# Row-block order for the memory keys, with the first chunk and memory rows in halves

**Trace summary.** One profiled execution on the slowest core, in us unless ns is written; L12 is line 12 of the kernel. 1 busy time (PEld: TensorE's weight loads), 2 busy tenths in 40 slices (PEclk: granted clock), 3 DMA queues, 4 the chain that ended last, 5 costly groups with the idle time before them and its releaser, 6 DMA issues.

```text
span 1325.9 us, 27603 instructions
## 1 busy us (share of the span) xinstructions
PE 1319.6 (100%) x10156; PEld 1294.4 (98%) x10156; DVE 854.1 (64%) x1313; ACT 632.8 (48%) x921; POOL 113.7 (9%) x163
## 2 busy tenths in 40 slices
PE   9999999999999999999999999999999999999999
PEld 8999999989999999999999999999999999999999
DVE  7768888775666578656554666564656655556664
ACT  7765666688444466434332443333434333344332
POOL 0021001210523112000001000001000001000000
PEclk9999999999999999999999999999999999999999
DMA  9985445755847855765548645447654546754554
GB/s 382 327 249 183 149 146 184 218 168 191 317 156 209 298 179 191 285 206 165 168 161 316 205 157 175 161 165 281 234 173 157 174 159 249 274 160 156 175 166 159
DMA packets 77693, 272.74 MB, mean 206 GB/s; under 512 B 8604, under 2 KB 17644, under 8 KB 75952
## 3 DMA queue, kind: packets, MB, share of 16 engines
q1 hardware_dynamic: 59184, 215.51, 48.0%
q0 software_dynamic: 18304, 56.31, 12.9%
q10 hardware_dynamic: 144, 0.09, 0.0%
HBM read 259.12 MB, written 13.77 MB: 206 GB/s over the span
## 4 chain that ended last, share of the span: by engine, by line
PE 92%; DVE 3%; DMA 2%; ACT 2%; issue 1%; SPq 0%; DVEq 0%; ACTq 0%
PE g L552 87%; PE m L552 4%; DMA raw<-in_stream 2%; DVE wlo L1551 1%; ACT arena L1056 1%; DVE b_lo L1537 0%; ACT whi L1074 0%; DVE arena L1534 0%; DMA arena<-in_memT 0%; DVE arena L1537 0%; PE m L757 0%; PE m L812 0%; PE m L786 0%; DVE a_lo L1537 0%; ACT b_hi L1056 0%
## 5 line engine op out<-in xcount | busy, mean ns | idle before, releaser
L1551 DVE TENSOR_TENSOR wlo<-raw,whi 128x1024 fp32r<-128x1024 f32 x388 | 475.2, 1235 | 304.9 <-ACT whi L1074 288.3
L1074 ACT ACTIVATE whi<-raw 128x1024 fp32r<-128x1024 f32 x388 | 408.7, 1060 | 458.4 <-PE g L552 403.3
L552 PE MATMUL g<-a_hi,whi 128*128 128x288 f32 x1632 | 350.6, 297 | 0.0
L552 PE MATMUL g<-a_lo,whi 128*128 128x288 f32 x1632 | 347.2, 295 | 0.0
L552 PE MATMUL g<-a_hi,wlo 128*128 128x288 f32 x1632 | 346.3, 295 | 0.0
L552 PE MATMUL g<-b_lo,whi 128*128 128x288 f32 x1344 | 288.3, 295 | 0.0
L552 PE MATMUL g<-b_hi,whi 128*128 128x288 f32 x1344 | 288.2, 295 | 0.0
L552 PE MATMUL g<-b_hi,wlo 128*128 128x288 f32 x1344 | 287.0, 295 | 0.0
L552 PEld LDWEIGHTS g<-a_hi,whi 128*128 128x128 f32 x1632 | 260.4, 188 | 4.3 <-issue 3.4
L552 PEld LDWEIGHTS g<-a_lo,whi 128*128 128x128 f32 x1632 | 262.3, 188 | 0.0
L552 PEld LDWEIGHTS g<-a_hi,wlo 128*128 128x128 f32 x1632 | 260.6, 188 | 0.0
(11 more groups left out here) (193 smaller groups left out, 747.3 us busy)
## 6 DMA issues: line engine op xcount, KB each, us to landing
raw<-in_stream SPq DMA_DIRECT2D x388, 512.0 KB, 3.6
arena<-v_scratch POOLq DMA_DIRECT2D x8, 2048.0 KB, 12.5
arena<-in_state_C POOLq DMA_DIRECT2D x16, 512.0 KB, 8.9
arena<-in_kdT POOLq DMA_DIRECT2D x8, 512.0 KB, 9.8
arena<-in_cache_mem_v POOLq DMA_DIRECT2D x8, 512.0 KB, 9.4
out_s_C<-arena POOLq DMA_DIRECT2D x8, 512.0 KB, 4.1
arena<-in_xT SPq DMA_DIRECT2D x4, 576.0 KB, 8.8
arena<-in_memT SPq DMA_DIRECT2D x4, 512.0 KB, 7.1
```

What stands on the lines that cost most here:

```text
L552: return pe.matmul(out, lhsT, rhs, start=start, stop=stop, skip_group_check=True)
L1074: act.activation(whi[:, s], raw[:, s], ACT.Copy).then_inc(sem["hi_done"], 1)
L1551: dve.tensor_tensor(wlo[:, s], raw[:, s], f32(whi[:, s]), SUB).then_inc(sem["chunk_split"], 1)
```

**Timings so far.**

| | us |
|---|---|
| median of 3 runs | 1327.61 (1327.0 to 1327.8) |
| the profiled execution's own time | 1327.67 |
| span of that execution's trace | 1325.9 |
| PE busy in the span | 1319.6 |
| DVE busy | 854.1 |
| ACT busy | 632.8 |

**Computes.**

```python
def memory_kv(mem, norm_mem, wk, wv, k_norm):
    B = mem.shape[0]
    mn = rms_norm(mem, norm_mem)
    k = rms_norm((mn @ wk).reshape(B, N_MEM, X_HEADS, X_HD), k_norm)
    v = (mn @ wv).reshape(B, N_MEM, X_HEADS, X_HD)
    return k, v
...
    h = rms_norm(x, p['norm_mix'])
    proj = h @ p['w_in']
```

**Modification.** The weights of the memory keys are sent by row blocks: both column groups of rows 0 to 511 first, then of the next 512 rows, and so on, so that the four accumulators stay open until chunks 6 and 7; VectorE copies the first two out in its step 6, ahead of the next split, and the others in step 7. The first chunk and the first four row tiles of memory are loaded in halves; `half_chunks` multiplies chunk 0 one row tile after the other. The later memory and x loads move to other places between the chunks, the preparation of memory rows and x rows and the squares of x to other chunks, and one warm-up matmul goes. The loads of cached values and of the first two biases on GpSimd's queue are sent after the new keys and values are stored. The memory values (`mv`) use `first_chunk`, which waits for `whi` first and for `wlo` after eight matmuls.

```diff
-WARM = 6
+WARM = 5
...
     every = range(0, D, CK * P)
-    out = tiles(w["wk_x"][0], every, range(0, XW, CW))
+    out = []
+    for r in every:
+        out += tiles(w["wk_x"][0], (r,), range(0, XW, CW))
...
-            for b in range(4):
-                chunk(b, ins["stream"][b], None)
+            def mem_load(b):
                 load(memT[:, CK * b:CK * b + CK, :], ins["memT"][:, CK * b:CK * b + CK, :], sem["mem_in"][b])
+
+            def x_load(b):
+                load(xT[:, CK * b:CK * b + CK, :], ins["xT"][:, CK * b:CK * b + CK, :], sem["x_in"][b])
+
+            for k in (0, 2):
+                load(raw[:, 0, k:k + 2, :].rearrange("p a b -> p (a b)"), ins["stream"][0][:, CW * k:CW * k + 2 * CW],
+                     sem["raw_half"] if k == 0 else sem["raw_ready"][0])
+                load(memT[:, k:k + 2, :], ins["memT"][:, k:k + 2, :], sem["mem_in"][2 * k])
+            chunk(1, ins["stream"][1], None)
+            chunk(2, ins["stream"][2], None)
+            mem_load(1)
+            chunk(3, ins["stream"][3], None)
+            mem_load(2)
             for b in range(4):
                 chunk(b, ins["stream"][RING + b], b + 1)
-                load(xT[:, CK * b:CK * b + CK, :], ins["xT"][:, CK * b:CK * b + CK, :], sem["x_in"][b])
+                if b == 0:
+                    mem_load(3)
+                else:
+                    x_load(b - 1)
                 if b == 1:
                     load(wg_raw[:, :], ins["gates"], sem["wg_in"])
+            x_load(3)
...
-                    load(memtok[:, j - 6, :], ins["mem_prompt"][0, (j - 6) * P:(j - 5) * P, :], sem["mtok_in"][j - 6])
+                    load(memtok[:, j - 6, :], ins["mem_prompt"][0, (j - 6) * P:(j - 5) * P, :], sem["mtok_in"][0])
...
-        for kt in range(12, KT):
-            beside[0].append(("mem_prep", kt))
+        for kt in range(8, KT):
+            beside[kt // 2 - 4].append(("mem_prep", kt))
         for kt in range(KT):
-            beside[2 + kt // 2].append(("x_prep", kt))
+            beside[4 + (kt + 1) // 3].append(("x_prep", kt))
         beside[7].append(("gate_weights",))
         for j in range(3):
-            beside[10 + j].append(("x_squares", j))
+            beside[9 + j].append(("x_squares", j))
...
+            def half_chunks():
+
+                for k in range(CK):
+                    if k == 0:
+                        pe.wait_ge(sem["act_once"], before["half_hi"] + 1)
+                    elif k == 2:
+                        pe.wait_ge(sem["hi_done"], 1)
+                    pe.wait_ge(sem["mem_hi"], k + 1)
+                    for j in range(2):
+                        mm(G[j][:, 0:CW], act_hi[1][:, k, j * P:(j + 1) * P], whi[:, 0, k, :], k == 0, False)
+                    if k == 0:
+                        pe.wait_ge(sem["dve_once"], before["half_lo"] + 1)
+                    elif k == 2:
+                        pe.wait_ge(sem["chunk_split"], 1)
+                    for j in range(2):
+                        mm(G[j][:, 0:CW], act_hi[1][:, k, j * P:(j + 1) * P], wlo[:, 0, k, :], False, False)
+                    pe.wait_ge(sem["mem_lo"], k + 1)
+                    for j in range(2):
+                        m = mm(G[j][:, 0:CW], act_lo[1][:, k, j * P:(j + 1) * P], whi[:, 0, k, :], False, False)
+                m.then_inc(sem["chunk_used"], 1)
...
-                if g <= KVA:
-                    first_chunk(c, 2 * g, 1 if g < KVA else 0, c % 4 == 0, c % 4 == 3, g < KVA, CK * (c % 4), each)
+                if c == 0:
+                    half_chunks()
+                elif g < KVA:
+                    first_chunk(c, 2 * (c % 2), 1, c < 2, c >= 6, True, CK * (c // 2), ("mem_hi", "mem_lo"))
+                elif g == KVA:
+                    first_chunk(c, 2 * g, 0, c % 4 == 0, c % 4 == 3, False, CK * (c % 4), each)
...
-                chunk(CH_MV + n, TL_MV + 2 * (n // 4), 1, n % 4 == 0, n % 4 == 3, True, kt0=CK * (n % 4))
+                first_chunk(CH_MV + n, TL_MV + 2 * (n // 4), 1, n % 4 == 0, n % 4 == 3, True, CK * (n % 4), None)
...
-            for c in range(RING - 1):
+            act.wait_ge(sem["raw_half"], 16)
+            A(whi[:, 0, 0:2], raw[:, 0, 0:2]).then_inc(sem["act_once"], 1)
+            act.wait_ge(sem["act_once"], now("half_hi"))
+            act.wait_ge(sem["par_in"], 16)
+            for kt in range(2):
+                mem_prep(kt)
+            act.wait_ge(sem["raw_ready"][0], 16)
+            A(whi[:, 0, 2:4], raw[:, 0, 2:4]).then_inc(sem["hi_done"], 1)
+            for kt in range(2, 4):
+                mem_prep(kt)
+            for c in range(1, RING - 1):
                 split(c)
-                if c == 0:
-                    act.wait_ge(sem["par_in"], 16)
-                for kt in range(CK * c, CK * c + CK):
+                for kt in range(2 + 2 * c, 4 + 2 * c):
...
+            dve.wait_ge(sem["act_once"], before["half_hi"] + 1)
+            tt(wlo[:, 0, 0:2], raw[:, 0, 0:2], f32(whi[:, 0, 0:2]), SUB).then_inc(sem["dve_once"], 1)
+            dve.wait_ge(sem["dve_once"], now("half_lo"))
+            for kt in range(2):
+                mem_prep(kt)
+            dve.wait_ge(sem["hi_done"], 1)
+            tt(wlo[:, 0, 2:4], raw[:, 0, 2:4], f32(whi[:, 0, 2:4]), SUB).then_inc(sem["chunk_split"], 1)
+            for kt in range(2, 4):
+                mem_prep(kt)
+            for c in range(1, RING - 1):
                 split(c)
-                for kt in range(CK * c, CK * c + CK):
+                for kt in range(2 + 2 * c, 4 + 2 * c):
...
-                split(c + RING - 1)
+                if c != 4 * KVA - 2:
+                    split(c + RING - 1)
...
-                if c % 4 == 3 and c // 4 != KVA or c == 4 * KVA + 4:
-                    q = c // 4 if c % 4 == 3 else KVA
+                if c % 4 == 3 and c // 4 not in (0, KVA) or c in (4 * KVA - 2, 4 * KVA + 4):
+                    q = c // 4 if c % 4 == 3 else KVA if c > 4 * KVA else 0
                     for j in range(2):
                         if j == 0:
                             dve.wait_ge(sem["tile0_done"], q + 1)
                         else:
-                            dve.wait_ge(sem["chunk_used"], 4 * q + 4)
+                            dve.wait_ge(sem["chunk_used"], 4 * q + 4 if q else 4 * KVA - 1)
...
+                if c == 4 * KVA - 2:
+                    split(c + RING - 1)
+                    for what in beside[c]:
...
-            move(vcache, ins["cache_swa_v"][0].rearrange("b w k d -> w b (k d)"), sem["swa_cache"])
...
-            bias_load(0)
-            bias_load(1)
             pool.wait_ge(sem["act_once"], before["ktok_out"] + 2)
...
+            move(vcache, ins["cache_swa_v"][0].rearrange("b w k d -> w b (k d)"), sem["swa_cache"])
+            bias_load(0)
+            bias_load(1)
             pool.wait_ge(sem["dve_once"], before["memk_ready"] + 8)
```

More of the change, by code:

```diff
@@ L205 @@
 conv_sig conv_y conv_y0 cp_dma cp_out cst_in par_in dve_once dve_step expo_ready ffn_hi ffn_lo h_fin hi_done
-kd_in km_in kw_ready c_out ms_sum rows_scr_out emx_out m_cp m_num m_hT m_hi m_kT m_lo num_act num_dve
+kd_in km_in kw_ready c_out ms_sum rows_scr_out raw_half m_cp m_num m_hT m_hi m_kT m_lo num_act num_dve
 m_root m_s r_ready hn_ready h_ss n0_in qin_ready mem_hi mem_lo memkv_out mix_hi mix_lo o_gate pe_once pm_ready pn_out
@@ L212 @@
 """
-SLOT_SIGNALS = dict(x_back=2, raw_ready=4, c_in=4, bt_in=2, rb_in=2, vdec_in=2, mv_in=4, mem_in=4, x_in=4, mtok_in=2, xtok_in=3)
+SLOT_SIGNALS = dict(x_back=2, raw_ready=4, c_in=4, bt_in=2, rb_in=2, vdec_in=2, mv_in=4, mem_in=5, x_in=4, mtok_in=1, xtok_in=3)
 ONCE = dict(
@@ L218 @@
                  xdp_T=1, xdv_mm=2, xdo_T=1),
-    act_once=dict(x_ssq=3, rstd_root=1, g_ln=1, ktok_out=2, gate_rows=1, krev_out=1, rm_root=1, kss_root=2, d_exp=1, dpw_out=1, dod_out=1,
+    act_once=dict(half_hi=1, x_ssq=3, rstd_root=1, g_ln=1, ktok_out=2, gate_rows=1, krev_out=1, rm_root=1, kss_root=2, d_exp=1, dpw_out=1, dod_out=1,
                   da_hi=4, km_out=2, xd_exp=1, xdp_out=2, od_act=1),
-    dve_once=dict(eps_ready=1, warm_zero=1, wg_ready=2, diag_ready=3, g_parts=1, rstd_x=1, g_nz=1, g_exps=1, kdup_out=2, vtok_out=2, vrev_out=1,
+    dve_once=dict(eps_ready=1, warm_zero=1, half_lo=1, wg_ready=2, diag_ready=3, g_parts=1, rstd_x=1, g_nz=1, g_exps=1, kdup_out=2, vtok_out=2, vrev_out=1,
                   gcols_out=4, rm_ready=1, memk_ready=8, qd_ready=4, d_max=1, qr_ready=3, dprob=1, dpn_out=1, da_lo=4, vm_ones=2, kd_ready=1, n_state=1, xd_max=1,
@@ L1084, in mem_prep @@
             def mem_prep(kt):
-                act.wait_ge(sem["mem_in"][kt // CK], 16)
+                act.wait_ge(sem["mem_in"][4 if kt in (2, 3) else kt // CK], 16)
                 A(act_hi[1][:, kt, 0:SEQ], memT[:, kt, :], scale=gcol[:, 16 + kt:17 + kt]).then_inc(sem["mem_hi"], 1)
@@ L1089, in mem_squares @@
             def mem_squares():
+                act.wait_ge(sem["mtok_in"][0], 32)
                 for j in range(2):
-                    act.wait_ge(sem["mtok_in"][j], 16)
```

(10 more changed lines are left out.)

**Forecast.** TensorE bounds the kernel (1319.6 of 1325.9 us busy). Of about 3 us won early most is lost before chunk 12; 0.8 us at `norm_x` and perhaps 0.4 us by earlier loading pass: -1.2 us, 1326.4 us, range 1324.4 to 1327.8.

**Effect.** Change in run time: +0.2%.

The changed kernel takes 1329.58 us (median of 17 runs, 1328.70 to 1331.51) against 1327.32 us before (17 runs, 1326.84 to 1327.83): slower by 2.26 us, ratio 1.002, 95% interval 1.0013 to 1.0027. The profiled execution took 1329.03 us, its span is 1327.2 us; it is 1.36 us slower than the profiled execution of the kernel before (1327.67 us), so the two traces can account for 1.36 of the 2.26 us. Ten of the 17 executions have a mean granted clock of 1.000 and a median of 1329.3 us; the other seven have 0.999 and a median of 1331.1 us.

The account below looks back on a forecast made before the run.

Parts of the forecast that it names:

- booked at 0: GpSimd's later loads: they stand where TensorE shows no wait, so moving them was counted as 0 us.
- Together about 3 us, which TensorE has in hand at chunk 8.: Start to chunk 8: TensorE starts about 1.2 us sooner and saves about 1.9 us of stalls before chunk 4.
- Most of the gain is lost to x rows that stand behind chunk 12's split.: Before chunk 12: most of about 3 us lost, as chunk 11 needs x row tiles prepared behind that split, starting at 39.55.
- The 0.70 us wait ahead of `norm_x` goes.: At 50.30 us: squares of x made one chunk earlier remove this wait and the stretch just before, about 0.8 us.
- The earlier squares: Squares of x made one chunk earlier, ahead of `norm_x`: part of the gain that passes, about 0.8 us.
- The memory values are worth 0.: The memory values' changed start stands where TensorE shows no wait, so it was counted as 0 us.
- The other side: x rows stall chunks 8 to 11 by a chunk, 1330.4 us.: Chunks 8 to 11: later x rows stall TensorE a chunk beyond the gain, about 2.8 us net; slower given 0.05.

**Why the prediction was wrong.**

The kernel got slower by 2.26 us (1327.32 to 1329.58), where 1326.4 us and no change were forecast. Three edits undo it: VectorE's copies of the first two accumulators put one step earlier, the load queue's wait for prepared memory rows put behind two more chunks, and GpSimd's loads sent early again. With all three the changed kernel takes 1327.10 us, level with the one before (ratio 0.9999, interval 0.9990 to 1.0009). The first two together are worth 1.1 us (from 1329.3 us, the median at full clock, to 1328.17), the third another 1.1 us, and 0.3 us of the median came from executions at a lower clock.

- **The main cause: at the step from the memory keys to x, TensorE finds its accumulators taken, and the rows of x come late as well.** Row-block order keeps all four accumulators open until the end of the memory keys. Chunk 8, the first of x, needs two of them at once, and VectorE copies them out only after a split that waits for its load and three rows of x. TensorE pauses 2.08 us and begins x 1.96 us later than before. The split of chunk 12, with the last rows of x behind it, is 1.34 us late too, and that alone is enough to hold `norm_x` back. With the copies put ahead of the split of chunk 8, and nothing else, chunk 8 moved from 33.08 to 30.74 us, but `norm_x` did not move (51.47 for 51.41 us) and the kernel took 1329.11 us. With the queue's wait moved alone the pause stayed (2.03 us) and it took 1329.66 us; with both 1328.17 us, and `norm_x` stood at 50.08.
- **The same pause sometimes lowers TensorE's clock.** Seven of 17 executions of the changed kernel have a mean granted clock of 0.999 and a median of 1331.1 us, against 1329.3 for the others. One such trace, of the changed kernel with GpSimd's loads early again, shows the granted clock at 0.50 after a pause of 2.69 us, and chunk 8 taking 4.57 us for 3.29. Of the three changed kernels that keep the pause 13 of 37 executions have a mean clock of 0.999, of the three without the pause none of 30. The Trainium skill, "TensorE: Matmul & The Clock Gate", section "Part 1: The HAM clock gate", says that the throttled half rate is the default state and that activity releases it; the trace agrees, with 0.50 right behind the pause and 1.00 from 38.1 us on. Why the clock falls in some executions only was not settled. In two traces at full clock the pause was 2.08 and 2.03 us, and in the only trace that shows the fall it was longer, mainly because the load of chunk 8 came 0.51 us later there.
- **The loads that GpSimd sends late cost about 1 us.** They were booked at 0, because TensorE showed no wait where they stood before. Where they went, a weight chunk came late (its split waited 2.92 us) and TensorE waited 0.78 us for the window scores. Sent early again in the changed kernel alone, they give back 0.9 us in executions at full clock, and 1.07 us on top of the other two edits (1328.17 to 1327.10). Sent late in the kernel before, they cost 0.67 us by medians, with an interval that reaches no change, and the trace of that run shows no net loss of TensorE's: a wait of 0.51 us at the scores stands in place of one of 0.48 us just ahead of them. The Trainium skill, "DMA: Bandwidth & Descriptors", section "Queues, rings and completion order", says that each DMA engine takes turns between the queues that have work; that fits a weight chunk held up by another queue's loads, but no run here shows the turns themselves.

The steps of the prediction:

- *"Together about 3 us, which TensorE has in hand at chunk 8."* This step failed. The 3 us were 1.2 us of an earlier start and 1.9 us of stalls ahead of chunk 4 that were to go. The start did move, by 1.38 us, but the stalls grew: from its start to chunk 4 TensorE took 14.23 us, for 13.13 before, and the lead at chunk 4 was 0.28 us. The first loads moved 212 GB/s in the first 6.7 us, for 260 before, and preparation of memory rows waited 0.97 and 1.44 us for loads; whether the halves are the reason was not tried alone. Then came the pause at chunk 8, which the prediction didn't look for: it followed loads and splits, and not who frees the accumulators.
- *Most of the gain is lost to x rows that stand behind chunk 12's split.* Right in kind. With the pause removed TensorE did wait for rows of x, and even with all three edits `norm_x` stands where it stood (50.26 for 50.30 us). But the load of chunk 12 was taken as fixed by bytes, and it came 1.34 us later. Two things can be behind that: the slower start of the loads (212 for 260 GB/s in 6.7 us are 0.3 MB less, some 0.8 us at the 383 GB/s that the changed kernel moved later, an estimate), and the queue, which now waits 5.4 us for memory rows that are prepared later. With that wait moved behind two more chunks the split of chunk 12 came only 0.12 us earlier (40.77 for 40.89) and nothing was gained (1329.66 us); together with the earlier copies it came at 40.05. How the delay divides between the two is open.
- *The 0.70 us wait ahead of `norm_x` goes.* It is gone, and the lag falls from 1.96 at chunk 8 to 1.11 us, but mostly by luck. The earlier squares were to bring the last `diag` forward; it started at 50.31 us for 49.91 before. It does follow the split of chunk 12 sooner (by 9.42 us for 10.36), but that split is 1.34 us later. TensorE no longer waits because it comes 1.88 us later itself (gates at 49.33 for 47.45).
- *The memory values are worth 0.* No wait of TensorE shows there in either trace; this part was not tried alone.
- *The other side: x rows stall chunks 8 to 11 by a chunk, 1330.4 us.* Near in time, but the first wait was for accumulators; the x rows are the next limit behind it, and about 1 us of the loss is that of GpSimd's loads, which lie outside this stretch. (The 2.8 us in it are a chunk of the memory keys; one of x takes 3.2 us.)

**What to carry to other kernels.**

When a loop order is turned so that more accumulators stay open, find out which engine frees them, and what stands in its queue between the last matmul and the copy, before counting what the new order saves. A load that is moved away from one stretch has to be priced in the stretch where it lands; that TensorE did not wait where it was says nothing of that. A lead at the start is only worth what the next full resource lets through: here rows of x that stand behind late loads take it back. Where two limits stand at the same place, undoing one of them shows nothing; undo both before calling either harmless.

**What the runs showed of the hardware.**

In one trace the granted clock of TensorE fell within a pause of 2.69 us and stayed at 0.50 for some 2.5 us of work; pauses of 2.08 and 2.03 us in two other traces were followed by a clock of 1.00. The slow matmuls cost 1.3 us there (4.57 for 3.29 us in chunk 8). Executions of the changed kernel fall into two groups, with medians of 1329.3 us (mean clock 1.000) and 1331.1 us (0.999). That the rest of that gap is a longer pause is not shown: the trace with the fall is one of another kernel, in which the pause was 0.6 us longer (2.69 for 2.08), mainly because a load came 0.51 us later.
